# One mLSTM step at each of the third to eighteenth pairs, with the compressed branch spread out, in a hybrid mLSTM and sparse-attention layer

## The chip, the cores and the metric

The kernel runs on one core of a Trainium2 chip. The metric is the device time of one execution in microseconds (us). Three runs of the kernel before took 950.96, 950.26 and 944.68 us; the median is 950.26. Engines are named as the profile names them: PE is the matrix engine (PEld its weight loads), DVE the vector engine, ACT the scalar engine, POOL the general-purpose engine, SP the one that mostly issues transfers.

## The reference

One step of a layer with two groups of heads, in float32, for a prompt of 512 tokens and for 8 sequences of 4 new tokens each over a paged cache of 2048 positions. Only the prompt part between the first and the second projection matters here, condensed to:

```python
def hybrid_layer(x, ...):
    z = x @ w_in + b_in                       # q, k, v, gates of both groups of heads
    h, c_new, n_new, m_new = mlstm_chunkwise(q, k, v, i, log_sigmoid(f), c0, n0, m0)
    mix_m = sigmoid(m_o) * head_norm(h, mlstm_norm_w)
    o_c, o_s, o_w = nsa_attend(n_q, ...)      # compressed, selected, window
    g = sigmoid(n_g)
    mix_n = g[0] * o_c + g[1] * o_s + g[2] * o_w
    x1 = layer_norm(ALPHA * x + concat([mix_m, mix_n]) @ w_out)
    ...                                       # conv FFN, second layer_norm

def mlstm step(carry, chunk):                 # 8 heads of 64; c: 64 x 64 a head
    dmat = where(causal, b_t - b_s + i_s, -inf); w_intra = exp(dmat - m_t)
    a = w_intra * (q @ k.T)
    num = a @ v + (c @ q) * w_inter;  den = max(|sum(a) + w_inter * (n . q)|, exp(-m_t))
    h = num / den;  c_new = sc * c + (wk * v).T @ k

def nsa_attend, one query block:              # 8 heads in 2 groups of 4
    p_c = softmax(q @ k_cmp.T + bias)         # 16 blocks of 32 positions in the prompt
    p_s = softmax(q @ k_sel.T + bias);  p_w = softmax(q @ k_win.T + bias)
    o = p @ v                                 # for each of the three branches
```

## The kernel before

The whole layer is one program, written out by hand as one block of instructions for each engine; the order in the block is the order on the engine. Engines wait for each other by counting semaphores: `x.then_inc(np_s, 1)` on one, `wait_ge(np_s, m + 1)` on the other. Between dependent instructions of one engine stands `link` or `step` (L467), a wait of the engine for its own last instruction.

The change touches one stage, the prompt's attention and mLSTM, between the projection `w_in` (and the 8 sequences' own attention) ahead of it and the projection `w_out` behind it. The 512 query tokens lie in four tiles of 128 (`QT` = 4). The attention is worked through in 32 **pairs** (`PAIRS`, L48): pair m belongs to tile i = m//8, does the selected branch for c = m%8 below 4 and the window branch from 4 on, and takes one head of each of the two key groups (hence pair). Its keys are all up to the tile's end, so pairs 0 to 7 are 128 columns wide, 8 to 15 256, 16 to 23 384, 24 to 31 512. A pair goes through these hands:

- PE `scores_n` (L2213) into banks 0 and 1, which the trace names q like every bank;
- DVE `logits` (L1433, L1437): adds the bias, takes the maximum, into `pb`, which the trace names xt;
- ACT `probs` (L979): the exponentials with their sums;
- DVE `gated` (L1443, L1446): divides by the sum and multiplies by the gate;
- PE `transposed` (L2223) into banks 4 and 5, one pair later; ACT `probs_t` (L988) copies them to `ptb` (whi in the trace);
- PE `values_n` (L2195, in the helper `output`) adds probabilities times values into bank 6, where a tile's eight pairs and its compressed branch pile up before DVE's `mixed` (L1451) takes them out.

PE's loop (L2285 to L2303) lags: at pair m it does the scores of m, the values of m-3, the transposes of m-2. ACT's loop does the exponentials of m and then the copies of m-2.

The **compressed branch** is a chain once per tile, all 8 heads at once: PE `cmp_scores` (L2185), DVE `cmp_scores` (L1410 to L1414), ACT `cmp_exp` (L966), DVE `cmp_probs` (L1420 to L1424), PE `cmp_transposed` (L2191), ACT `cmp_probs_t` (L972), PE `cmp_values` (L2195 too). For tile 0 it stands ahead of and inside pairs 0 and 1, for a later tile in the pairs 3 to 5 of the tile before.

The **mLSTM** works on four rounds of 128 tokens. A round has four steps, on PE `exponents` (L2245), `states` (L2255, L2262), `scores` (L2271) and `values` (L2279), all in banks 2 and 3, and on DVE `decay` (L1458), `carry` (L1470 to L1476), `products` (L1481) and `divided` (L1489 to L1498), with one exponential of ACT (L1005) between the first and the third. The tiles of the DVE side are smem and zt in the trace. PE does a step at each even pair, DVE at each odd one, so a round takes a tile's eight pairs. Two steps for the norm of the heads (`centred_heads` L1507 and L1508, `head_variance` L1512 and L1513) follow on DVE during the next tile. POOL prepares the inputs of the rounds (L725, L741).

Ahead of pair 0, PE turns the token columns (the loop at L2160: 5 x 12 transposes into banks 4, 5 and 7, which ACT and DVE copy at L955, L957, L1391 and L1393), and then makes the compressed keys and values (L2171, L2172, copied at L962 and L1397).

Of the kernel before, what the change touches and what calls it, by code (L numbers as in the profile page):

```python
# [203 lines left out]
def layer(nc, a):  # L204
    with ExitStack() as ctx:
# [559 lines left out]
        def _(act):  # L765
# [186 lines left out]
            for i in range(QT + 1):  # L952
                n = 128 if i < QT else NS
                act.wait_ge(tok_t, 3 * i + 2)
                act.activation(tk[0:n, i, :], bank[5][0:n, :], ACT.Copy, scale=QS).then_inc(tok_k_ev, 1)  # L955
                act.wait_ge(tok_t, 3 * i + 3)
                act.activation(tkv[0:n, i, :, :].rearrange("p k c -> p (k c)"), bank[7][0:n, :],  # L957
                               ACT.Copy).then_inc(tok_k_ev, 1)


            act.wait_ge(np_kv, 1)
            act.activation(kcp, bank[6][:, 0:16], ACT.Copy).then_inc(np_kvs, 1)  # L962
# [27 lines left out]
            cmp_exp(0)  # L990
# [138 lines left out]
        def _(dve):  # L1129
# [257 lines left out]
            dve.wait_ge(prep, 3)  # L1387
            for i in range(QT + 1):
                dve.wait_ge(tok_t, 3 * i + 1)
                if i < QT:  # L1390
                    dve.tensor_copy(tv[:, i, :, 0:HD], bank[4].rearrange("p (h c) -> p h c", h=H)).then_inc(tok_v_ev, 1)  # L1391
                else:
                    dve.tensor_copy(tvs, bank[4][0:NS, :]).then_inc(tok_v_ev, 1)  # L1393


            dve.wait_ge(np_kv, 1)
            dve.tensor_tensor(vblk, bank[7][:, 0:HD].unsqueeze(1).broadcast_to([128, H, HD]),  # L1397
                              bc(k128("hblk"), HD), ALU.mult).then_inc(np_kvs, 1)
            dve.wait_ge(tb_in, 16)
            dve.wait_ge(np_z, 1)  # L1400

            def cmp_scores(i):
                n, x0 = 4 * i + 4, 415 - 128 * i
                if i == 1:
                    dve.wait_ge(tb_rest, 16)
                dve.wait_ge(np_cs, i + 1)
# [117 lines left out]
            cmp_scores(0)  # L1524
            for m in range(PAIRS + 1):
                i, c = m // 8, m % 8
                if c == 3 and i >= 1:
                    mixed(i - 1)
                if m < PAIRS:
                    logits(m)  # L1530
                if m == 0:
                    cmp_probs(0)
                if m >= 1:
                    gated(m - 1)
                if m < PAIRS and i + 1 < QT:
                    if c == 3:
                        cmp_scores(i + 1)
                    if c == 4:
                        cmp_probs(i + 1)
                if m % 2 == 1:  # L1540
                    mlstm[c // 2](i)
                elif c == 0 and i >= 1:
                    centred_heads(i - 1)
                elif c == 2 and i >= 1:
                    head_variance(i - 1)
            head_variance(QT - 1)
# [312 lines left out]
        def _(pe):  # L1859
# [292 lines left out]
            for i in range(QT + 1):  # L2152
                n = 128 if i < QT else NS
                for b, tiles, free, at in ((4, range(Z_MV, Z_MV + 4), tok_v_ev, i),
                                           (5, range(Z_MK, Z_MK + 4), tok_k_ev, 2 * i - 1),
                                           (7, (Z_CK, Z_CV, Z_SV, Z_WV), tok_k_ev, 2 * i)):
# [7 lines left out]
            pe.wait_ge(tok_v_ev, QT + 1)  # L2164
            pe.wait_ge(tok_k_ev, 2 * QT + 2)
            pe.wait_ge(g_col, 1)
            b7, b6 = bank[7], bank[6]
            for i in range(QT):
                for g in range(NG):
                    p = slice(64 * g, 64 * g + 64)  # L2170
                    pe.matmul(b6[p, 4 * i:4 * i + 4], tkv[:, i, 0, p], wkey[:, g, :], start=True, stop=True)  # L2171
                    mm = pe.matmul(b7[p, 0:HD], wrep[:, g, 16 - 4 * i:80 - 4 * i], tkv[:, i, 1, p], start=(i == 0), stop=(i == QT - 1))  # L2172
            mm.then_inc(np_kv, 1)
            pe.wait_ge(np_kvs, 2)
# [4 lines left out]
            def cmp_scores(i):  # L2179
                if i >= 1:  # L2180
                    pe.wait_ge(np_cv, i)
                for h in range(H):
# [15 lines left out]
            def cmp_values(i):  # L2198
                pe.wait_ge(np_cv, i + 1)
                if i >= 1:  # L2200
                    pe.wait_ge(np_mx, i)
                for j in range(GQ):
                    for h in (j, GQ + j):
                        mm = output(i, h, vblk[:, h, :], cpt, start=(j == 0))
# [22 lines left out]
            def values_n(m):  # L2227
                i, k, j = m // 8, m // 4 % 2, m % 4
                pe.wait_ge(np_te, NG * m + 2)
                for kk in range(i + 1):  # L2230
                    for g in range(NG):
                        mm = output(i, GQ * g + j, tkv[:, kk, 2 + k, 64 * g:64 * g + 64],
                                    ptb[:, m % 2, g, 128 * kk:128 * kk + 128], stop=(k == 1 and kk == i))
# [5 lines left out]
            def exponents(c):  # L2239

                pe.wait_ge(ml_r, c + 1)
                if c >= 1:
                    pe.wait_ge(ml_cb, c)
                for q in range(2):
# [39 lines left out]
            cmp_scores(0)  # L2284
            for m in range(PAIRS + LAG + 1):  # L2285
                i, c = m // 8, m % 8
                if m < PAIRS:
                    scores_n(m)
                if m == 1:
# [7 lines left out]
                if m < PAIRS and i + 1 < QT:  # L2297
                    if c == 3:
                        cmp_scores(i + 1)
                    if c == 5:  # L2300
                        cmp_transposed(i + 1)
                if m < PAIRS and m % 2 == 0:
                    mlstm[c // 2](i)  # L2303
# [263 lines left out]
```

## Time and profile before

| | |
|---|---|
| median of three runs | 950.26 us |
| the profiled execution, device time | 953.72 us |
| its span (first to last instruction) | 951.7 us |
| mean granted clock of TensorE | 0.929 |
| busy: PE, PEld, DVE, ACT, POOL | 869.8, 788.2, 593.6, 405.3, 135.3 us |

The clock of TensorE over the span, in 40 equal slices of 23.8 us and in tenths of full speed, reads 9999999888989569899669999999999999999997, where a 9 is 90% or more; its two levels are 1.2 and 2.4 GHz. The stage of the change lies in slices 13 to 19. A row of the timeline has the time of its start in the span, its duration, engine, line, operation, output and inputs, and how many instructions it stands for; in brackets the wait ahead of it and what ended that. In a row of the windows a busy time is the time in which an engine had at least one instruction running.

### The profile page before, as it was taken

How to read it: one execution, taken by the hardware profiler on the slowest of the kernel's cores; microseconds unless marked ns; L12 is line 12 of the kernel's file. 1: busy time of each engine (PE TensorE's matmuls, PEld its weight loads, DVE VectorE, ACT ScalarE, POOL GpSimd, SP SyncE). 2: the span in 40 equal slices, each digit the busy share in tenths (PEclk: the TensorE clock that was granted, in tenths of full speed). 3: DMA queues.
4: the chain of work that ended last, by engine and by line, in shares of the span. 5: the costliest groups of instructions: out<-in, count | busy, mean ns of one | idle time of the engine just before them, and what ended most of it. 6: DMA issues, size and time to landing. Idle time of an engine off the chain costs nothing.

```text
span 951.7 us, 20066 instructions
## 1 busy us (share of the span) xinstructions
PE 869.8 (91%) x7843; PEld 788.2 (83%) x7843; DVE 593.6 (62%) x1227; ACT 405.3 (43%) x769; POOL 135.3 (14%) x248
## 2 busy tenths in 40 slices
PE   6999988998898898896679999999999999999994
PEld 6998877876787665665558999999999999999993
DVE  4622346431424578687856858888888888746466
ACT  4333344544522335456113346555555555322223
POOL 2022214243352000000020001111111111000000
PEclk9999999888989569899669999999999999999997
DMA  9277787677556000000235222222222222232312
GB/s 318 72 216 227 250 283 225 190 233 211 155 174 222 1 1 2 1 2 7 95 119 204 90 67 89 84 80 84 87 89 90 89 90 78 79 97 79 97 57 94
DMA packets 54704, 112.46 MB, mean 118 GB/s; under 512 B 6969, under 2 KB 32346, under 8 KB 54162
## 3 DMA queue, kind: packets, MB, share of 16 engines
q1 hardware_dynamic: 46890, 90.54, 29.3%
q0 software_dynamic: 6528, 17.83, 6.1%
q10 hardware_dynamic: 1192, 2.81, 0.8%
q8 instruction: 62, 1.02, 0.4%
q14 instruction: 32, 0.26, 0.1%
HBM read 105.54 MB, written 12.40 MB: 124 GB/s over the span
## 4 chain that ended last, share of the span: by engine, by line
PE 78%; DVE 11%; DMA 4%; ACT 3%; issue 3%; another core or an unknown queue 0%; ACTq 0%; SPq 0%; POOLq 0%; POOL 0%; DVEq 0%
PE q L1876 31%; PE q L1874 29%; PE q L2195 2%; DMA wring<-in_w_out 2%; PE q L1938 2%; DMA arena<-in_pool 2%; DVE xt L1433 2%; PE q L1926 1%; PE q L1992 1%; PE q L2223 1%; PE q L2213 1%; ACT whi L988 1%; PE q L1949 1%; PE q L2160 1%; DVE xt L1446 1%
## 5 line engine op out<-in xcount | busy, mean ns | idle before, releaser
L498 DVE TENSOR_TENSOR wring_r<-wring,whi_r 128x1024 fp32r<-128x1024 f32 (+1 forms) x101 | 120.2, 1191 | 169.5 <-ACT whi_r L495 169.2
L1874 PE MATMUL q<-arena_r,whi_r 128*128 128x256 f32 x712 | 212.9, 299 | 13.5 <-DVE wring_r L498 11.2
L1876 PE MATMUL q<-arena_r,whi_r 128*128 128x288 f32 (+1 forms) x712 | 214.7, 301 | 0.0
L1876 PE MATMUL q<-arena_r,wring_r 128*128 128x288 f32 (+1 forms) x712 | 214.0, 301 | 0.0
L1874 PE MATMUL q<-arena_r,wring_r 128*128 128x256 f32 x712 | 203.2, 285 | 0.0
L495 ACT ACTIVATE whi_r<-wring 128x1024 fp32r<-128x1024 f32 (+1 forms) x101 | 104.3, 1033 | 211.3 <-PE q L1876 202.7
L1876 PE MATMUL q<-xt_r,whi_r 128*128 128x290 f32 (+1 forms) x552 | 166.2, 301 | 0.0
L1874 PE MATMUL q<-xt_r,whi_r 128*128 128x256 f32 x552 | 157.2, 285 | 0.0
L1874 PEld LDWEIGHTS q<-arena_r,whi_r 128*128 128x128 f32 x712 | 138.0, 194 | 22.9 <-DVE wring_r L498 8.9
L1876 PEld LDWEIGHTS q<-arena_r,whi_r 128*128 128x128 f32 x712 | 138.1, 194 | 0.1
L1874 PEld LDWEIGHTS q<-arena_r,wring_r 128*128 128x128 f32 x712 | 137.9, 194 | 0.0
L1876 PEld LDWEIGHTS q<-arena_r,wring_r 128*128 128x128 f32 x712 | 137.6, 193 | 0.0
L1874 PEld LDWEIGHTS q<-xt_r,whi_r 128*128 128x128 f32 x552 | 106.7, 193 | 0.0
L1876 PEld LDWEIGHTS q<-xt_r,whi_r 128*128 128x128 f32 x552 | 106.3, 193 | 0.0
L979 ACT ACTIVATE xt<-xt 128x128 f32<-128x128 f32 (+3 forms) x64 | 35.4, 554 | 55.5 <-DVE xt L1437 55.5
L553 POOL DMA_DIRECT2D arena<-in_pool x64 | 34.5, 538 | 133.6 <-PE q L1938 67.8
L823 ACT ACTIVATE mixt<-q 128x512 f32<-128x512 f32 x40 | 23.9, 597 | 68.6 <-PE q L1926 57.9
L1876 PE MATMUL q<-zt_r,whi_r 128*128 128x288 f32 x176 | 51.9, 297 | 0.0
L1874 PE MATMUL q<-zt_r,whi_r 128*128 128x256 f32 x176 | 49.1, 280 | 0.0
L760 POOL COPY smem<-zt 128x2 f32<-128x2 f32 x42 | 8.9, 211 | 278.4 <-ACT zt L1095 278.4
L2195 PEld LDWEIGHTS q<-whi,arena 128*64 128x64 f32 x320 | 19.1, 150 | 31.5 <-ACT whi L988 27.3
L581 POOL DMA_DIRECT2D arena<-in_pool x64 | 34.4, 537 | 54.2 <-issue 23.1
(446 smaller groups left out, 1570.8 us busy)
## 6 DMA issues: line engine op xcount, KB each, us to landing
wring<-in_w_up SPq DMA_DIRECT2D x42, 512.0 KB, 3.3
wring<-in_w_in SPq DMA_DIRECT2D x27, 512.0 KB, 5.2
arena<-in_pool SPq DMA_DIRECT2D x64, 192.0 KB, 3.6
arena<-in_pool POOLq DMA_DIRECT2D x64, 192.0 KB, 4.2
wring<-in_w_down SPq DMA_DIRECT2D x24, 448.0 KB, 3.3
arena<-in_pool SPq DMA_DIRECT2D x64, 64.0 KB, 2.3
arena<-in_pool POOLq DMA_DIRECT2D x64, 64.0 KB, 2.6
wring<-in_w_out SPq DMA_DIRECT2D x8, 512.0 KB, 10.9
```

Source lines behind the costliest of these rows:

```text
L495: return eng.activation(out, src, ACT.Copy)
L498: return eng.tensor_tensor(out, src, hi.bitcast(F32), ALU.subtract)
L553: eng.dma_start(pages[:, o % PAGE_RING, :], rows[k][:, 0:384]).then_inc(pg_land[o % PAGE_RING], 16)
L581: eng.dma_start(home[:, s, :], rows[s][:, 384:512]).then_inc(land, 16)
L823: act.activation(skt[i % SG], t, ACT.Copy).then_inc(nd_te, 1)
L979: act.activation(v, v, ACT.Exp, bias=mxs[:, 4 + slot, g:g + 1], accum_out=dens[:, slot, g:g + 1]).then_inc(np_e, 1)
L988: act.activation(ptb[:, m % 2, g, 0:w], bank[4 + g][:, 0:w], ACT.Copy).then_inc(np_te, 1)
L1433: ins = dve.tensor_tensor_reduce(out=pb[:, slot, g, 0:w], in0=bank[g][:, 0:w], in1=tb[:, GQ * g + j, 384 - 128 * i:512], scale=1.0, scalar ...
L1874: pe.matmul(out[:, 0, 0:HALF], w, x[:, 0:HALF], start=(kk == 0 and n == 0), stop=(end and n == 2))
L1876: mm = pe.matmul(out[:, 1, 0:width - HALF], w, x[:, HALF:width], start=(kk == 0 and n == 0), stop=(end and n == 2))
L1938: mm = pe.matmul(bank[4][32 * k:32 * k + 32, 128 * s + 64 * e:128 * s + 64 * e + 64], wslide[:, e, h, 12 - 4 * u:44 - 4 * u], pg, start=(i ...
L2195: return pe.matmul(bank[6][p, 128 * j:128 * j + 128], v, probs, start=start, stop=stop, skip_group_check=True)
```

## The change

Each part in words, and then the core of the diff.

- The token columns become functions. They are called inside pair 0 (three tiles) and pair 1 (two) behind the scores, on PE, ACT and DVE alike, and use banks 2, 3 and 6 in place of 4, 5 and 7. The compressed keys and values follow in pair 1 on PE, and their copies at pair 2 on ACT and DVE.
- One mLSTM step at each of the pairs 2 to 17 in place of one at every second pair of all 32: step (m-2)%4 of round (m-2)//4. On PE it stands right behind the scores of the pair and ahead of the values and transposes. ACT's exponential stands at m%4 = 3. The norm's two steps move to the pairs 6, 7, 10, 11, 14, 15, 18, 19.
- On ACT the copies of pair m-2 stand ahead of the exponentials of pair m.
- The compressed branch of a tile is spread over its own pairs: scores on PE at c = 3, DVE at 4, ACT at 5, DVE at 6, PE's transpose at 7, ACT's copy at c = 0 of the next tile, the values at c = 2 there. Since it now comes last into bank 6, the start of the sum moves from `cmp_values` to `values_n`.

```diff
 # ACT
             for m in range(PAIRS + LAG):
                 i, c = m // 8, m % 8
+                if m < 2:
+                    for n in ((0, 1, 2), (3, 4))[m]:
+                        token_columns(n)
+                if m == 2:
+                    act.wait_ge(np_kv, 1)
+                    act.activation(kcp, bank[6][:, 0:16], ACT.Copy).then_inc(np_kvs, 1)
+                if 2 < m < 4 * QT + 2 and m % 4 == 3:
+                    act.wait_ge(ml_x, (m - 3) // 4 + 1)
+                    act.activation(wx, wx, ACT.Exp).then_inc(ml_w, 1)
+                if m >= LAG:
+                    probs_t(m - LAG)
                 if m < PAIRS:
                     probs(m)
-                if m == 0:
-                    cmp_probs_t(0)
-                if c == 3 and i + 1 < QT:
-                    cmp_exp(i + 1)
-                if m >= LAG:
-                    probs_t(m - LAG)
-                if c == 5 and i + 1 < QT:
-                    cmp_probs_t(i + 1)
-                if m < PAIRS and c == 2:
-                    act.wait_ge(ml_x, i + 1)
-                    act.activation(wx, wx, ACT.Exp).then_inc(ml_w, 1)
+                if m < PAIRS and c == 5:
+                    cmp_exp(i)
+                if m >= 8 and c == 0:
+                    cmp_probs_t(i - 1)
 # DVE
-            for m in range(PAIRS + 1):
+            for m in range(PAIRS + 2):
...
-                if m >= 1:
+                if 1 <= m <= PAIRS:
                     gated(m - 1)
+                if m < 2:
+                    for n in ((0, 1, 2), (3, 4))[m]:
+                        token_columns(n)
+                if m == 2:
+                    dve.wait_ge(np_kv, 1)
+                    dve.tensor_tensor(vblk, bank[7][:, 0:HD].unsqueeze(1).broadcast_to([128, H, HD]),
+                                      bc(k128("hblk"), HD), ALU.mult).then_inc(np_kvs, 1)
+                if m < PAIRS and c == 4:
+                    cmp_scores(i)
+                if m < PAIRS and c == 6:
+                    cmp_probs(i)
+                if 2 <= m < 4 * QT + 2:
+                    mlstm[(m - 2) % 4]((m - 2) // 4)
+                if 6 <= m < 4 * QT + 6 and m % 4 == 2:
+                    centred_heads((m - 6) // 4)
+                if 6 <= m < 4 * QT + 6 and m % 4 == 3:
+                    head_variance((m - 7) // 4)
 # PE
             for m in range(PAIRS + LAG + 1):
                 i, c = m // 8, m % 8
                 if m < PAIRS:
                     scores_n(m)
+                if m == 0:
+                    for n in range(3):
+                        token_columns(n)
                 if m == 1:
-                    cmp_transposed(0)
+                    for n in range(3, QT + 1):
+                        token_columns(n)
+                    cmp_keys_and_values()
+                if 2 <= m < 4 * QT + 2:
+                    mlstm[(m - 2) % 4]((m - 2) // 4)
+                if m >= 8 and c == 2:
+                    cmp_values(i - 1)
                 if m >= LAG + 1:
-                    if (m - LAG - 1) % 8 == 0:
-                        cmp_values((m - LAG - 1) // 8)
                     values_n(m - LAG - 1)
                 if LAG <= m < PAIRS + LAG:
                     transposed(m - LAG)
-                if m < PAIRS and i + 1 < QT:
-                    if c == 3:
-                        cmp_scores(i + 1)
-                    if c == 5:
-                        cmp_transposed(i + 1)
-                if m < PAIRS and m % 2 == 0:
-                    mlstm[c // 2](i)
+                if m < PAIRS and c == 3:
+                    cmp_scores(i)
+                if m < PAIRS and c == 7:
+                    cmp_transposed(i)
```

How the instructions stand on **PE** from the scores of the third pair on, before (in these rows q0 stands for banks 0 and 1, q1 for 2 and 3, q2 for 4 and 5, q3 for 6 and 7):

```order
L2213 MATMUL q0<-zt 128x128 x2
L2223 MATMUL q2<-cst,xt 128x128 x2
L2255 MATMUL q1<-zt,arena 64x65 x8
L2213 MATMUL q0<-zt 128x128 x2
L2195 MATMUL q3<-xt 64x128 x8
L2195 MATMUL q3<-whi,arena 64x128 x2
L2223 MATMUL q2<-cst,xt 128x128 x2
L2185 MATMUL q3<-xt,zt 128x8 x8
L2213 MATMUL q0<-zt 128x128 x2
L2195 MATMUL q3<-whi,arena 64x128 x2
L2223 MATMUL q2<-cst,xt 128x128 x2
L2271 MATMUL q1<-zt 128x128 x8
```

The same three pairs on PE after the change (its scores are L2209, its transposes L2219, its values L2193, its mLSTM steps L2249, L2259 and L2275):

```order
L2209 MATMUL q0<-zt 128x128 x2
L2249 MATMUL q1<-mixt,gl 128x512 x2
L2219 MATMUL q2<-cst,xt 128x128 x2
L2209 MATMUL q0<-zt 128x128 x2
L2259 MATMUL q1<-zt,arena 64x65 x8
L2193 MATMUL q3<-whi,arena 64x128 x2
L2219 MATMUL q2<-cst,xt 128x128 x2
L2183 MATMUL q3<-xt,zt 128x4 x8
L2209 MATMUL q0<-zt 128x128 x2
L2275 MATMUL q1<-zt 128x128 x8
L2193 MATMUL q3<-whi,arena 64x128 x2
L2219 MATMUL q2<-cst,xt 128x128 x2
```

The rows of q1, the mLSTM, moved from behind the transposes of every second pair to a place between the scores (q0) and the values (q3) of each pair.

On **ACT**, around the first exponential of the mLSTM, before (L979 the exponentials of a pair, L988 the copies, L1005 the mLSTM, L966 the compressed branch):

```order
L979 ACTIVATE xt<-xt 128x128 x4
L988 ACTIVATE whi<-q2 128x128 x2
L1005 ACTIVATE smem<-smem 128x1024
L979 ACTIVATE xt<-xt 128x128 x2
L966 ACTIVATE xt<-xt 128x8x8
L988 ACTIVATE whi<-q2 128x128 x2
L979 ACTIVATE xt<-xt 128x128 x2
```

And after (L975 the exponentials, L984 the copies, L996 the mLSTM, L993 the copy of the compressed keys):

```order
L975 ACTIVATE xt<-xt 128x128 x2
L993 ACTIVATE xt<-q3 128x16
L984 ACTIVATE whi<-q2 128x128 x2
L975 ACTIVATE xt<-xt 128x128 x2
L996 ACTIVATE smem<-smem 128x1024
L984 ACTIVATE whi<-q2 128x128 x2
L975 ACTIVATE xt<-xt 128x128 x2
```

The copies of pair m-2 moved from behind the exponentials of pair m to ahead of them, and the mLSTM's exponential, where there is one, ahead of both.

## Rows read from the trace of the kernel before

**Rows 1.** Head of the profile's page.

```profile
span 951.7 us, 20066 instructions
```

**Rows 2.** Windows: stretch and length; busy PE, PEld, DVE, ACT, POOL; clock, DMA, GB/s.

```profile
292.40:304.00 11.60, 9.98 (x105) 8.70 (x105) 5.72 (x10) 5.59 (x11) 3.08 (x3) 1.00 0.96 372
304.00:309.69 5.69, 4.47 (x19) 2.69 (x19) 3.72 (x21) 1.40 (x7) 1.90 (x2) 0.56 0.01 2
309.69:332.25 22.56, 20.25 (x138) 15.65 (x138) 12.92 (x61) 8.32 (x38) 1.05 (x1) 0.58 0.01 1
332.25:366.44 34.19, 30.99 (x213) 21.44 (x213) 23.60 (x89) 13.60 (x52) 1.89 (x1) 0.70 0.00 1
366.44:374.15 7.71, 5.96 (x37) 3.13 (x36) 7.30 (x24) 3.44 (x13) 0.00 (x0) 1.00 0.00 0
374.15:434.13 59.98, 52.48 (x489) 37.24 (x489) 47.48 (x140) 33.50 (x88) 0.00 (x0) 0.94 0.01 1
434.13:446.37 12.24, 8.51 (x93) 6.28 (x92) 8.39 (x22) 5.84 (x11) 0.00 (x0) 1.00 0.01 1
sum 153.97, PE 132.64 PEld 95.14 DVE 109.14 ACT 71.69 POOL 7.92; mean PE 18.95 PEld 13.59 DVE 15.59 ACT 10.24 POOL 1.13
```

**Rows 3.** Waits in 292.40 to 446.37: engine, line, releaser: sum, times, longest.

```profile
PEld q L2195 <- ACT whi L988: 27.3, 20, 2.3
DVE xt L1433 <- PE q L2213: 18.9, 12, 2.8
```

**Rows 4.** Timeline of pair 30, 512 columns wide, at full clock.

```profile
429.24 1.06 ACT L988 ACTIVATE whi<-q 128x512 f32<-128x512 f32 x2
430.35 1.09 PE L2195 MATMUL q<-whi,arena 128*64 128x128 f32 x16 [0.97 <-ACT whi L988]
431.37 1.09 PE L2223 MATMUL q<-cst,xt 128*128 128x128 f32 x8
432.30 1.90 PE L2279 MATMUL q<-arena,smem 128*128 128x65 f32 x16
434.13 1.13 PE L2213 MATMUL q<-zt 64*128 64x512 f32 x4
```

**Rows 5.** Timeline of PE, steps at half clock.

```profile
313.33 0.80 PE L2213 MATMUL q<-zt 64*128 64x128 f32 x4
...
317.01 3.17 PE L2185 MATMUL q<-xt,zt 64*128 64x8 f32 x13
...
323.81 2.08 PE L2271 MATMUL q<-zt 64*128 64x128 f32 x16
...
343.59 1.98 PE L2262 MATMUL q<-zt 64*128 64x65 f32 x16
...
353.95 1.12 PE L2195 MATMUL q<-whi,arena 128*64 128x128 f32 x8 [1.52 <-ACT whi L988]
```

**Rows 6.** Windows of the tile smem (the mLSTM), and two lines of DVE's norm.

```profile
302.28:446.37 144.09, 7.59 (x64) 7.46 (x64) 22.47 (x31) 4.19 (x4) 0.00 (x0) 0.82 0.01 4
...
L1508 DVE SCALAR_TENSOR_TENSOR zt<-s,zt 128x512 f32<-128x512 f32 x4 | 2.8, 692 | 0.1
L1507 DVE TENSOR_REDUCE s<-zt 128x8 f32<-128x512 f32 x4 | 2.7, 677 | 0.0
```

**Rows 7.** Windows of 4 us each, where the granted clock rises.

```profile
324.00:328.00 4.00, 4.00 (x29) 3.11 (x31) 2.08 (x12) 1.10 (x7) 0.00 (x0) 0.50 0.01 2
328.00:332.00 4.00, 4.00 (x36) 3.17 (x34) 2.68 (x13) 1.69 (x9) 0.00 (x0) 0.93 0.00 0
```

**Rows 8.** Timeline of POOL and DVE, where they run at once.

```profile
307.72 1.89 POOL L725 TENSOR_TENSOR mixt<-gmx,cst 8x1024 f32<-8x1024 f32 x1 [4.05 <-PE q L2245]
...
308.66 0.97 DVE L1437 TENSOR_SCALAR xt<-xt 128x2 f32<-128x2 f32 x1
```

**Rows 9.** Timeline of PE, a pair 384 columns wide at full clock.

```profile
400.44 0.92 PE L2213 MATMUL q<-zt 64*128 64x384 f32 x4
401.28 0.88 PE L2195 MATMUL q<-whi,arena 128*64 128x128 f32 x12
```

More of the change, by code:

```diff
@@ L949, in _, with token_columns @@
                     decode_half(*half)
-            for i in range(QT + 1):
+            def token_columns(i):
                 n = 128 if i < QT else NS
                 act.wait_ge(tok_t, 3 * i + 2)
-                act.activation(tk[0:n, i, :], bank[5][0:n, :], ACT.Copy, scale=QS).then_inc(tok_k_ev, 1)
+                act.activation(tk[0:n, i, :], bank[3][0:n, :], ACT.Copy, scale=QS).then_inc(tok_k_ev, 1)
                 act.wait_ge(tok_t, 3 * i + 3)
-                act.activation(tkv[0:n, i, :, :].rearrange("p k c -> p (k c)"), bank[7][0:n, :],
+                act.activation(tkv[0:n, i, :, :].rearrange("p k c -> p (k c)"), bank[6][0:n, :],
                                ACT.Copy).then_inc(tok_k_ev, 1)
-            act.wait_ge(np_kv, 1)
-            act.activation(kcp, bank[6][:, 0:16], ACT.Copy).then_inc(np_kvs, 1)
             def cmp_exp(i):
@@ L1385, in _, with token_columns @@
                     gate_columns()
-            dve.wait_ge(prep, 3)
-            for i in range(QT + 1):
+            def token_columns(i):
                 dve.wait_ge(tok_t, 3 * i + 1)
                 if i < QT:
-                    dve.tensor_copy(tv[:, i, :, 0:HD], bank[4].rearrange("p (h c) -> p h c", h=H)).then_inc(tok_v_ev, 1)
+                    dve.tensor_copy(tv[:, i, :, 0:HD], bank[2].rearrange("p (h c) -> p h c", h=H)).then_inc(tok_v_ev, 1)
                 else:
[L1393 to L1400, printed above, removed]
+                    dve.tensor_copy(tvs, bank[2][0:NS, :]).then_inc(tok_v_ev, 1)
             def cmp_scores(i):
                 n, x0 = 4 * i + 4, 415 - 128 * i
-                if i == 1:
+                if i == 0:
                     dve.wait_ge(tb_rest, 16)
+                    dve.wait_ge(np_z, 1)
                 dve.wait_ge(np_cs, i + 1)
@@ L2151, in _, with token_columns @@
             pe.wait_ge(z_act, 13)
-            for i in range(QT + 1):
+            b7, b6 = bank[7], bank[6]
+            def token_columns(i):
                 n = 128 if i < QT else NS
-                for b, tiles, free, at in ((4, range(Z_MV, Z_MV + 4), tok_v_ev, i),
-                                           (5, range(Z_MK, Z_MK + 4), tok_k_ev, 2 * i - 1),
-                                           (7, (Z_CK, Z_CV, Z_SV, Z_WV), tok_k_ev, 2 * i)):
+                for b, tiles, free, at in ((2, range(Z_MV, Z_MV + 4), tok_v_ev, i),
+                                           (3, range(Z_MK, Z_MK + 4), tok_k_ev, 2 * i - 1),
+                                           (6, (Z_CK, Z_CV, Z_SV, Z_WV), tok_k_ev, 2 * i)):
                     if i >= 1:
@@ L2161, in _, with cmp_keys_and_values @@
                     mm.then_inc(tok_t, 1)
[L2164 to L2174, printed above, removed]
+            def cmp_keys_and_values():
+                pe.wait_ge(tok_v_ev, QT + 1)
+                pe.wait_ge(tok_k_ev, 2 * QT + 2)
+                pe.wait_ge(g_col, 1)
+                for i in range(QT):
+                    for g in range(NG):
+                        p = slice(64 * g, 64 * g + 64)
+                        pe.matmul(b6[p, 4 * i:4 * i + 4], tkv[:, i, 0, p], wkey[:, g, :], start=True, stop=True)
+                        mm = pe.matmul(b7[p, 0:HD], wrep[:, g, 16 - 4 * i:80 - 4 * i], tkv[:, i, 1, p], start=(i == 0), stop=(i == QT - 1))
+                mm.then_inc(np_kv, 1)
             def q_of(h, i):
@@ L2199, in cmp_values @@
                 pe.wait_ge(np_cv, i + 1)
-                if i >= 1:
-                    pe.wait_ge(np_mx, i)
                 for j in range(GQ):
                     for h in (j, GQ + j):
-                        mm = output(i, h, vblk[:, h, :], cpt, start=(j == 0))
+                        mm = output(i, h, vblk[:, h, :], cpt)
                 mm.then_inc(np_o, 1)
@@ L2232, in values_n @@
                         mm = output(i, GQ * g + j, tkv[:, kk, 2 + k, 64 * g:64 * g + 64],
-                                    ptb[:, m % 2, g, 128 * kk:128 * kk + 128], stop=(k == 1 and kk == i))
+                                    ptb[:, m % 2, g, 128 * kk:128 * kk + 128], start=(m % 8 == 0 and kk == 0),
+                                    stop=(k == 1 and kk == i))
                 mm.then_inc(np_pv, 1)
```

28 lines of the change are left out of this document (11 added, 17 removed).

## Prediction

> **What bounds the kernel now.** I read the busy time by stretch first, the waits second, and the timeline of one pair third. The span is 951.7 us [rows 1] and the device time of that execution 953.72, so 2.0 us lie around it. The change touches one stage alone, from 292.40 to 446.37 us; what stands ahead of it and behind it keeps its order. I cut the stage where the scores of a pair start on PE [rows 2]: 11.60 us before pair 0; pairs 0 and 1, 5.69; pairs 2 to 7 (128 columns), 22.56; pairs 8 to 15 (256), 34.19; pairs 16 and 17 (384), 7.71; pairs 18 to 30, 59.98; pair 31 with all that trails it, 12.24. The reader is to see that no engine is full. DVE has 109 us of work in 154, ACT 72 (the sum of that view) [rows 2], and PE reads as full partly because it runs at half clock: 0.56, 0.58 and 0.70 of the clock are granted in the first three stretches of pairs, against 1.00 and 0.94 later.
>
> So the stage is a loop of waits. The two that matter [rows 3]: PE's values wait for ACT's copies (27.3 us over 20 waits), and DVE's logits wait for PE's scores (18.9 over 12). The timeline of pair 30 shows the first one turning [rows 4]: ACT copies the turned probabilities of pair 28 only after it has done the exponentials of pair 30, from 429.24 to 430.30; PE starts its values at 430.35, turns the next pair, runs an mLSTM step of 1.90, and only at 434.13 come the scores on which logits, exponentials and the next copy depend. Whatever sits in that circle is paid on the clock of the wall.
>
> **The change, part by part.**
>
> *Start of the stage.* The turned token columns (60 transposes), the copies of them and the compressed keys and values are not removed: they go between the scores of pairs 0, 1 and 2. What leaves the path is the first compressed scores with their chain, and the two pairs that stood behind all this. Now pair 2's scores start at 309.69. After the change the stretch before them holds the 11.60 us less the compressed scores (some 1.6 us in it, half of the 3.2 below), plus two narrow score steps of at most 0.80 [rows 5] and waits where logits stand ahead of copies; I take these as even, so pair 2 starts at about 304.0. **Gain 5.7**; if none of the 5.69 us of pairs 0 and 1 were covered it would be 0.
>
> *Pairs 2 to 17* now take one mLSTM step each, instead of one in two. Before, they took 22.56 + 34.19 + 7.71 = 64.46 us. Two prices bound them after, and the clock picks between them.
>
> At full clock DVE sets the pace. It did 12.92 + 23.60 + 7.30 = 43.82 us in these pairs. One mLSTM round costs it (22.47 + 2.7 + 2.8) / 4 = 7.0 us [rows 6], and about two rounds move in: 14, or 15 with the small operations. 58.8 us of work at the density of DVE's densest stretch, 7.30 in 7.71 (0.947), is 62 us. So 2.4 less than now, although the work doubles: the slack that DVE has there is filled.
>
> At half clock PE sets it, since every step then doubles and the mLSTM step stands between a pair's scores and the previous pair's values. Rows at half clock [rows 5]: a step at 128 columns at most 0.80, at 256 columns 1.12; the mLSTM scores 2.08; half of a states step 1.98; the mLSTM values are only seen at full clock, 1.90 [rows 4], so between 1.9 and 3.8. I take 2.7 for a mean mLSTM step. Six narrow pairs at 2.1 for three steps (they overlap a little), ten wide ones at 3.4, sixteen steps at 2.7 and two compressed scores at 3.2 (3.17 is seen for 13 of 16 matmuls; the three without a record would add 0.7 at most) make 12.6 + 34 + 43.2 + 6.4 = 96 us. That is 31.5 more than now.
>
> With s the share of this work at half clock, the stretch takes 62 + 34 s. Before, the granted clock gives half-clock shares of 0.84, 0.60 and 0 in the three stretches, by time 0.61. I take 0.45, because of what PE did before the clock rose: from 324 to 328 it was busy for 4.00 of 4.00 us at 0.50, and in the next 4 us the granted clock is 0.93 [rows 7]. At half clock the new order leaves PE nothing to wait for, so such stretches should come more often. Cost at 0.45: 62 + 15.3 - 64.46 = **12.9 lost**.
>
> DVE's work meets POOL's there. POOL's 7.9 us of mLSTM preparation [rows 2] follow the rounds, so they come into pairs 2 to 17. While POOL ran 1.89 us from 307.72, a DVE operation on two columns took 0.97 us [rows 8]; I count 1 us for such meetings, as much as before, so nothing in the difference. The Trainium skill, GPSIMD Engine Reference, section 1 (Specifications), says that both engines share the SBUF interfaces and contend when DVE has two SBUF inputs or a two-port mode; by that alone up to POOL's whole 7.9 us could be added and the forecast would be 948 instead of 940. The row agrees that one operation pays, with 0.97 us at most.
>
> *Pairs 18 to 31* keep no mLSTM, and ACT now copies before its exponentials. That breaks the circle: the copy follows the transposes of the same PE step at once, and the values come one step later, behind the next scores, which last 1.13 [rows 4] against 1.06 for the copy. So PE's own steps set the pace. At 384 columns a step is 0.84 start to start (400.44 to 401.28) [rows 9], a pair 2.5; at 512 columns 1.02, 0.93 and 1.13 [rows 4], a pair 3.1. Six and eight of them: 39.8. Two compressed scores at 1.6 (half of 3.2) and two compressed values at 1.1 (16 matmuls, as in the 1.09 row of [rows 4]): 5.4. The tail stays 12.24 less the 3.1 that I have counted: 9.1. Sum 54.3 against 59.98 + 12.24 = 72.22. I leave 0.9 for waits on the copies of the output bank and take **17 gained**. What is late next is PE itself; ACT needs 33.50 us and DVE 47.48 in the first 59.98 of these, mLSTM included, so both have room.
>
> Sum: 5.7 - 12.9 + 17 = 9.8 less, or in general 25.1 - 34 s. 953.72 - 9.8 = 943.9 for a profiled execution. The timed runs have a median of 950.26, 3.5 below the profiled one; I take the same difference from it: 940.
>
> **The rivals.**
>
> *The clock holds* (s up to 0.1). For it: the stage's first 11.60 us ran at 1.00 with PE busy 9.98, and the pairs after it become denser. Against it: 0.56 came right behind. It gives 22 to 25 less: 925 to 928.
>
> *The clock stays at half* in pairs 2 to 17, and PE becomes the bound there. Place: between the scores of pairs 2 and 18. Price: 34 s. From s = 0.74 on it eats all of the 25.1; at s = 1 the change is 9 slower, 959; if the half clock then goes on through pairs 18 to 23, each costs up to 2.5 more, some 12 in all: 971. For it: half-clock shares of 0.84 and 0.60 in the same pairs now. Against: pairs 16 and 17 had 1.00, the later ones 0.94.
>
> *The circle stays* in pairs 18 to 31, because the copy then waits for the transposes instead of the exponentials, and only the seven mLSTM steps of about 1.9 leave: 13 instead of 17 and more of it lost in pairs 8 to 17. 5.7 - 12.9 + 13 = 5.8 less: 944.5. For it: DVE's waits for scores (18.9) are untouched by ACT's order. Against: the largest wait is the one on ACT.
>
> **How the numbers follow.** Forecast 0.48 (s from 0.2 to 0.7: 932 to 949, centre 940); clock holds 0.18; circle stays 0.12; clock at half 0.22, of which 0.10 stays below 960 and 0.12 goes beyond. The range 925 to 960 leaves out that 0.12 and some 0.08 of the first rival. One per cent, about what a measurement here can tell from no change, is 940.8 and 959.8. Below 940.8 lie half of the forecast (0.25), the holding clock (0.18) and a little of the third rival (0.02): 0.45. Above 959.8: 0.12. Between: 0.43.
>
> **What would show it.** Pair 2's scores start near 304 us (term one). Between the scores of pair 2 and of pair 18 lie 62 to 96 us, with DVE near 59 busy; the granted clock of that stretch gives s, and 77 us go with 0.45. From the scores of pair 18 to the copy of the last outputs lie about 55 us at 1.00, with PE's waits for ACT's copies nearly gone. If these waits stay near 27 us, the third rival holds. If the stage is shorter while pairs 2 to 17 take 90 us or more, my price of the second part is wrong; if DVE's busy time in the stage leaves 109 us by more than 3, the meetings with POOL are mispriced. A difference outside the stage that is more than 2 us would make the whole accounting wrong.

## The result, and the profile after

The changed kernel takes 940.37 us (median of 10 runs, 938.17 to 944.53) against 950.5 for the kernel before (10 runs): a ratio of 0.9911, 95% interval 0.989 to 0.9933. The forecast was 940. Its profiled execution has a device time of 938.17 and this head:

```profile
span 936.2 us, 20069 instructions
```

The same three cuts as in [rows 2], at the scores of pair 0, 2 and 18 and at the copy of the last outputs (in the kernel before, the first turned columns at 292.40 stand for pair 0). Columns: stretch, length, busy time of PE, PEld, DVE, ACT, POOL, granted clock, DMA share, GB/s.

```profile
287.26:298.55 11.29, 9.38 (x100) 7.92 (x100) 5.68 (x21) 6.93 (x18) 0.98 (x1) 1.00 0.99 381
298.55:376.99 78.44, 71.12 (x509) 50.29 (x507) 61.78 (x198) 26.67 (x100) 6.95 (x6) 0.72 0.01 1
376.99:433.06 56.07, 52.27 (x483) 36.21 (x482) 42.84 (x143) 37.76 (x99) 0.00 (x0) 0.97 0.01 1
sum 145.80, PE 132.77 PEld 94.42 DVE 110.31 ACT 71.36 POOL 7.92; mean PE 44.26 PEld 31.47 DVE 36.77 ACT 23.79 POOL 2.64
```

| part of the stage | before | forecast | after |
|---|---|---|---|
| start, up to pair 2 (A) | 17.29 | -5.7 | 11.29 (-6.0) |
| pairs 2 to 17 (B) | 64.46 | +12.9 | 78.44 (+14.0) |
| pair 18 to the last copy (C) | 72.22 | -17 | 56.07 (-16.2) |
| stage | 153.97 | -9.8 | 145.80 (-8.2) |

Each term stands within 1.1 us of its forecast. The two profiles differ by more, 15.5 us: 5.1 lie ahead of the stage (292.40 against 287.26) and 2.2 behind it, in code that the change leaves alone. The windows from 200 to 240 and from 260 to 280 us show where, first of before, then of after:

```profile
200.00:240.00 40.00, 36.76 (x472) 29.88 (x471) 9.07 (x15) 16.77 (x29) 14.95 (x28) 0.89 0.70 208
260.00:280.00 20.00, 18.67 (x191) 16.28 (x192) 6.33 (x13) 4.86 (x8) 8.34 (x14) 0.83 0.69 229
```

```profile
200.00:240.00 40.00, 37.29 (x512) 30.85 (x510) 9.28 (x16) 19.46 (x40) 15.55 (x29) 1.00 0.74 217
260.00:280.00 20.00, 19.11 (x229) 16.40 (x226) 3.15 (x7) 3.12 (x5) 14.04 (x17) 0.98 0.55 181
```

The granted clock ahead of the stage differs between executions, and the change has no part in that: in a second profile of the changed kernel (below) it is 0.89 and 0.84 in these two windows, and the stage begins at 291.81. Over all the runs below, the stage began between 283 and 292 us. So kernels are compared here by their medians and by the three parts of the stage, not by whole spans. One of the four runs of the kernel with columns ahead (944.21) counts as slow: it is in that kernel's median of 937.86 below, which is 935.59 without it, and not in its ratio.

The waits that answer to [rows 3], in the whole stage, and two that have grown:

```profile
DVE xt L1425 <- PE q L2209: 17.5, 16, 5.0
PEld q L2193 <- ACT whi L984: 7.5, 10, 1.0
PEld q L2259 <- DVE smem L1450: 4.7, 2, 4.4
...
PEld q L2283 <- DVE smem L1473: 4.0, 3, 2.1
```

PE's values hardly wait for ACT's copies any more: 7.5 us instead of 27.3. DVE's wait for the scores stays (17.5). What has grown are waits of the mLSTM's steps on PE for DVE: the states (L2259) for the decay (L1450), 0.9 us before, and the values (L2283) for the products (L1473), which had none. The longest, 4.2 us on the matmuls, is one event, in the timeline of DVE, POOL and PE (start, duration, engine, line):

```profile
299.64 1.04 DVE L1429 TENSOR_SCALAR xt<-xt 128x2 f32<-128x2 f32 x1
...
300.78 3.17 DVE L1438 TENSOR_SCALAR xt<-xt,gcol 128x128 f32<-128x128 f32 x2
...
304.47 1.21 DVE L1450 TENSOR_TENSOR smem<-q,cst 128x1024 f32<-128x1024 f32 x1
306.40 0.60 DVE L1438 TENSOR_SCALAR xt<-xt,gcol 128x128 f32<-128x128 f32 x2
```

```profile
297.57 3.08 POOL L741 TENSOR_TENSOR zt<-arena,emp 128x520 f32<-128x520 f32 x3 [11.11 <-issue]
300.84 1.89 POOL L725 TENSOR_TENSOR mixt<-gmx,cst 8x1024 f32<-8x1024 f32 x1 [0.18 <-PE q L2249]
302.81 1.05 POOL L741 TENSOR_TENSOR zt<-arena,emp 128x520 f32<-128x520 f32 x1
```

```profile
305.74 1.14 PE L2259 MATMUL q<-zt,arena 128*64 128x65 f32 x16 [4.19 <-DVE smem L1450]
```

The two columns of L1429 end at 300.68, as POOL's first run ends at 300.65; the two tiles of L1438, which take 0.60 us a moment later, take 3.17 and end at 303.95, as POOL's next run ends at 303.86. These operations took 3.4 us longer than usual, and PE, which had only the states to do, waited 4.2.

### The profile page after: what moved, and what is told of

Its sections match the earlier page's. It is cut to its first block, busy times and chain, and to the rows that moved or that the text cites. A ratio compares the mean times of both kernels' runs of the same rounds, so it can differ in the third digit from the quotient of the medians.

```text
span 936.2 us, 20069 instructions
## 1 busy us (share of the span) xinstructions
PE 863.5 (92%) x7843; PEld 780.6 (83%) x7843; DVE 595.0 (64%) x1227; ACT 405.0 (43%) x769; POOL 135.4 (14%) x248
## 4 chain that ended last, share of the span: by engine, by line
PE 73%; DVE 11%; DMA 6%; issue 5%; ACT 2%; POOLq 2%; SPq 1%; POOL 0%; ACTq 0%; DVEq 0%
PE q L1872 30%; PE q L1870 27%; DMA arena<-in_pool 4%; PE q L2209 2%; PE q L2193 2%; DMA wring<-in_w_out 2%; PE q L2219 2%; POOLq L517 1%; PE q L1934 1%; DVE xt L1425 1%; PE q L1922 1%; DVE xt L1438 1%; PE q L2283 1%; PE q L1945 1%; PE q L2183 1%
## 5 line engine op out<-in xcount | busy, mean ns | idle before, releaser
L1870 PE MATMUL q<-arena_r,whi_r 128*128 128x256 f32 x712 | 211.3, 297 | 12.9 <-DVE wring_r L498 10.6
L984 ACT ACTIVATE whi<-q 128x128 f32<-128x128 f32 (+3 forms) x64 | 24.8, 435 | 66.5 <-PE q L2219 66.4
L1093 ACT ACTIVATE zt<-cst,sm 128x512 f32<-128x512 f32 x42 | 30.5, 725 | 26.7 <-DVE cst L1790 26.7
```

The source lines that it names most:

```text
L984: act.activation(ptb[:, m % 2, g, 0:w], bank[4 + g][:, 0:w], ACT.Copy).then_inc(np_te, 1)
L1093: act.activation(u[:, 2:514], t[:, 0:T], ACT.Identity, bias=b, scale=-1.0)
L1870: pe.matmul(out[:, 0, 0:HALF], w, x[:, 0:HALF], start=(kk == 0 and n == 0), stop=(end and n == 2))
```

## The experiments

Unless said otherwise an edit is made to the changed kernel. A, B and C are the three parts, in us, cut in each profile as above; the clock is the one granted in B.

| kernel | median us | ratio to before (95%) | A | B (clock) | C | B + C |
|---|---|---|---|---|---|---|
| changed, again | 940.34 | 0.9893 (0.986 to 0.9926) | 11.29 | 79.41 (0.72) | 56.06 | 135.5 |
| ACT's order undone | 945.44 | 0.9958 (0.9932 to 0.9983) | 11.28 | 76.87 (0.71) | 60.52 | 137.4 |
| columns ahead again | 937.86 | 0.9898 (0.9847 to 0.9948) | 12.64 | 71.29 (0.81) | 54.98 | 126.3 |
| POOL later | 935.28 | 0.9848 (0.9818 to 0.9877) | 11.29 | 74.60 (0.75) | 54.96 | 129.6 |
| before, ACT's order only | 937.56 | 0.9854 (0.9817 to 0.9891) | 17.48 | 62.34 (0.72) | 65.79 | 128.1 |
| mLSTM at every 2nd pair | 930.34 | 0.9793 (0.9765 to 0.9822) | 11.29 | 57.30 (0.79) | 66.15 | 123.5 |
| mLSTM at pairs 16 to 31 | 940.18 | 0.988 (0.9854 to 0.9905) | 11.29 | 46.31 (0.74) | 87.14 | 133.5 |
| mLSTM behind transposes | 941.36 | 0.9876 (0.9821 to 0.9932) | 11.29 | 77.49 (0.76) | 60.31 | 137.8 |
| POOL later, 24 matmuls more | 937.39 | 0.9861 (0.9814 to 0.9908) | 11.29 | 75.01 (0.94) | 55.30 | 130.3 |
| every 2nd pair, POOL later | 927.66 | 0.9739 (0.9717 to 0.976) | 11.29 | 53.78 (0.81) | 68.92 | 122.7 |
| the same, 10 matmuls more | 932.42 | 0.9784 (0.9736 to 0.9831) | 11.29 | 56.26 (0.88) | 68.89 | 125.2 |

**The changed kernel again.**

> The changed kernel once more, to see which parts of the stage repeat. Forecast's reading: from the scores of pair 0 to those of pair 2 11.3 us, from pair 18 to the copy of the last outputs 56.1 us, both within 1 us of the first profile; only the part from pair 2 to pair 18 (78.4) moves, by 34 us times the change of its half-clock share. Rival: the first or third part moves by more than 2 us as well. Device time 936 to 945.

A repeats to 0.01 us and C too; B came out 1.0 longer. So A and C can be read from one profile, and B to about 1 us, as far as one repeat tells. A profile need not lie near its kernel's median: that of columns ahead is the execution of 928.59 us, 9.3 below the median, and that of the steps at pairs 16 to 31 is 7.0 below.

**ACT's order undone.**

```diff
+                if m < PAIRS:
+                    probs(m)
                 if m >= LAG:
                     probs_t(m - LAG)
-                if m < PAIRS:
-                    probs(m)
```

> ACT's exponentials of pair m stand ahead of the copies of pair m-2 again, all else as changed. Forecast (the circle on ACT is what the order broke): the copy comes after two exponentials of 0.7 us more, so a pair at 512 columns takes about 4.1 us instead of 3.1; from pair 18 to the last copy 66 us instead of 56, waits of PE's values for ACT's copies there 15 us or more instead of 9; time 950 to 953. Rival (the gain there came from the mLSTM steps that left, not from ACT's order): that part stays within 2 us of 56, time 940 to 943.

C grew by 4.45 us, less than half of the 10 that I expected, and the median by 5.1 to 945.44, where I had 950 to 953. B came out 1.6 shorter. The waits from pair 18 on show the circle itself, first here, then in the changed kernel:

```profile
PEld q L2193 <- ACT whi L984: 15.0, 11, 1.8
```

```profile
PEld q L2193 <- ACT whi L984: 7.5, 10, 1.0
DVE xt L1425 <- PE q L2209: 5.9, 7, 2.5
```

So the circle is real, but in the changed kernel, where no mLSTM step follows, it is worth 4.4 of the 16 us of C.

**The kernel before with ACT's order alone** (the same two calls exchanged there).

> The kernel before with one edit: ACT's copies of pair m-2 ahead of its exponentials of pair m. Forecast (the order alone is worth what undoing it cost the changed kernel, 4.5 us from pair 18 on, and as much again in pairs 8 to 17 at most): from pair 18 to the last copy 66 to 69 us instead of 72.2, from pair 2 to pair 18 60 to 64, time 942 to 946. Rival (the waits of the values for the copies, 27.3 us, are all on the path): those two parts together 20 us or more shorter, time 930 or less. Second rival (before, the mLSTM step at every second pair covered the copy anyway): 948 to 951.

A gain of 12.2 us in the median (949.71 for before in that comparison), and 8.4 in the stage (153.97 to 145.61), C 6.4 shorter and B 2.1: in the stage as much as the whole change, whose 8.2 ended at 145.80. B and C stand at the forecast's numbers (C 0.2 below them), far from the first rival's 20. The forecast of the time failed: 937.56 where I had 942 to 946. The other 3.8 us of the median no part of the stage shows; the code ahead of it varies by as much from run to run.

**Token columns ahead of pair 0 again.**

```diff
+            for n in range(QT + 1):
+                token_columns(n)
+            cmp_keys_and_values()
             for m in range(PAIRS + LAG + 1):
...
-                if m == 0:
-                    for n in range(3):
-                        token_columns(n)
-                if m == 1:
-                    for n in range(3, QT + 1):
-                        token_columns(n)
-                    cmp_keys_and_values()
```

(the same on ACT and DVE)

> Token columns and compressed keys and values stand ahead of pair 0 again on PE, ACT and DVE; the compressed branch stays spread. Forecast (overlap of the columns with pairs 0 and 1 gave half, the departed compressed scores the rest): pair 2's scores start 3 to 6 us later after the stage's first instruction than the 11.3 us, time 943 to 947. Rival (only the departed compressed scores gave the gain): at most 1.5 us later, time 940 to 942. In both the clock of pairs 2 to 17 may shift, which is read apart.

In A the rival holds: A is 1.35 us longer, not 3 to 6. The overlap of columns with pairs gave 1.35 of the 6.0 us. Where the other 4.65 lie shows when A is cut at the scores of pair 0:

```profile
283.13:292.29 9.16, 8.39 (x93) 7.26 (x93) 3.74 (x8) 5.41 (x10) 0.98 (x1) 1.00 1.05 403
292.29:295.77 3.48, 0.98 (x11) 0.60 (x8) 2.71 (x12) 1.08 (x6) 2.10 (x3) 1.00 0.45 177
```

Against the 11.60 and 5.69 of [rows 2], 2.4 us are gone ahead of pair 0, where the first compressed scores stood, and 2.2 in pairs 0 and 1. The rest of the compressed chain left those two pairs, but so did PE's first mLSTM step, which stands at pair 2 now: its share of the 2.2 is moved into B and not saved, and how large it is was not tried. B fell by 7 in this profile. POOL's work met the pairs elsewhere here, and the states waited 1.7 us at most. The median lies below both forecasts.

**POOL's later work behind the first carry.**

```diff
+                if i == 2:
+                    pool.wait_ge(ml_ce, 1)
                 if i >= 2:
                     masked_rows(i)
```

> POOL's masked rows of round 2 and weighted values of rounds 2 and 3 wait until DVE has done the first carry; nothing else moves. If POOL's work is what held DVE up in pair 2: DVE's scaling of two 128x128 tiles there takes 0.6 us instead of 3.17, its negation 0.17 instead of 1.04, PE's states wait for decay about 1 us instead of 4.2, and pair 18 starts at least 3 us sooner after pair 2: 75 us or less. If that stall is also what let the clock fall, the half-clock share falls too and the part takes 62 to 70 us, time 925 to 932. Rival (DVE was late for another reason): the durations stay, time 940.

```profile
302.81 1.04 DVE L1431 TENSOR_SCALAR xt<-xt 128x2 f32<-128x2 f32 x1
...
303.96 0.60 DVE L1440 TENSOR_SCALAR xt<-xt,gcol 128x128 f32<-128x128 f32 x2
```

```profile
300.75 3.08 POOL L741 TENSOR_TENSOR zt<-arena,emp 128x520 f32<-128x520 f32 x3 [11.11 <-issue]
308.03 1.89 POOL L725 TENSOR_TENSOR mixt<-gmx,cst 8x1024 f32<-8x1024 f32 x1 [4.20 <-DVE zt L1464]
310.00 1.05 POOL L741 TENSOR_TENSOR zt<-arena,emp 128x520 f32<-128x520 f32 x1
```

With POOL's later work moved to where DVE waits for PE, the same scaling takes 0.60 us, and the states wait 1.62 instead of 4.19. B is 3.8 shorter, the median 5 below the changed kernel. POOL's hold of DVE is shown. The two columns (L1431 here) still took 1.04 us, where I expected 0.17: POOL's first run, which the edit leaves in place, ended with them at 303.83. That the stall let the clock fall is not shown: it fell all the same, 6.1 us into B (at 307.8) instead of 3.3 (at 301.9).

**One mLSTM step at every second pair.** This undoes what the change is named for and keeps the rest.

```diff
-                if 2 <= m < 4 * QT + 2:
-                    mlstm[(m - 2) % 4]((m - 2) // 4)
+                if 2 <= m < 8 * QT + 2 and m % 2 == 0:
+                    mlstm[(m - 2) // 2 % 4]((m - 2) // 8)
```

(on PE and DVE; ACT's exponential at m%8 = 3, the norm's steps at m%8 = 2 and 3 from m = 10 on)

> The changed kernel with one mLSTM step at every second pair from pair 2 to 32 (as dense as before), the exponential of ACT and the two norm steps moved with it; token columns, ACT's order and the spread compressed branch as changed. Forecast by its terms (crowding the steps cost 12.9 us ahead of pair 18 and gave 13 behind it): pair 2 to 18 about 65 us, pair 18 to the last copy 69, the sum 134 as now (134.5), time 938 to 943. Rival (crowding the steps at half clock cost more than it gave back at full clock): pair 2 to 18 below 60, sum 126 to 130, time 932 to 936. Second rival (crowding them is what gains): sum 140 or more, time 946 or more.

The first rival holds, beyond its range: eight steps less take 21.1 us from B, and eight more add 10.1 to C.

```profile
297.97:355.27 57.30, 50.44 (x374) 35.28 (x371) 45.11 (x169) 25.44 (x100) 6.94 (x6) 0.79 0.01 2
355.27:421.42 66.15, 62.86 (x618) 45.39 (x618) 59.31 (x172) 39.15 (x100) 0.00 (x0) 1.00 0.01 1
```

In C a step costs 10.1 / 8 = 1.3 us, at a clock of 1.00. In B it costs 2.6. The time at half clock in B is (1 - 0.72) / 0.5 x 78.4 = 43.9 us in the changed kernel and 24.1 here: 19.8 us less. If PE set the pace through all of that time, so that only half of the work got done in it, that is 9.9 of the 21.1; the other 11.2 are 1.4 a step. This is an estimate from the granted clocks, and where PE did not set the pace the clock's part is smaller.

**All sixteen steps at pairs 16 to 31**, one each (the same code with m - 16).

> All sixteen mLSTM steps at the pairs 16 to 31, one each, where the clock was full in every run; the rest as changed. If the steps cost by the clock under which they run (1.5 us each behind pair 18, up to 3.7 ahead of it): pair 2 to 18 42 to 50 us, pair 18 to the last copy 55 + 14 x 1.5 = 76 to 80, sum 118 to 128 against 134.5 of the change, time 924 to 934. Rival (crowding itself is the cost, at any clock, since the step stands between scores and values): behind pair 18 85 us or more, sum 132 or more, time 938 or more.

The rival holds. C is 87.14 against 54.96 without any step (POOL later): 32.2 us for 14 steps, 2.3 each, against 1.3 at every second pair. The clock has a part in it: it was 1.00 there without the steps and is 0.92 with them, which is (1 - 0.92) / 0.5 x 87.14 = 13.9 us at half clock and, by the same estimate, up to 7.0 of the 32.2; without them a step is 1.8. PE's waits there name the other reason:

```profile
PEld q L2283 <- DVE smem L1473: 5.4, 3, 2.7
PEld q L2259 <- DVE smem L1450: 5.2, 3, 2.9
...
PEld q L2275 <- DVE zt L1468: 2.9, 2, 1.5
```

With steps at every second pair no row of this kind comes to more than 0.2 us in B, where the changed kernel has 4.7 and 4.0 (4.4 of the 4.7 are the event with POOL; with POOL later 2.1 and 3.9 are left). At every pair the next step on PE needs what DVE made in the same pair behind logits and scaling. At every second pair a whole pair lies between.

**The mLSTM step behind the transposes** of its pair on PE, as before the change.

> The changed kernel with its one mLSTM step a pair behind the pair's transposes and compressed branch on PE, where before had it, instead of between scores and values; all else as changed. If the place costs (a step that waits for DVE holds up the pair's values and transposes behind it): pair 2 to 18 68 us or less instead of 78.4, time 930 or less. Rival (the crowding costs, since a round's next step comes one pair after DVE's part of the last one, wherever it stands in the pair): pair 2 to 18 within 4 us of 78, time 938 to 942.

The rival holds: B 77.49 and a median of 941.36, as in the changed kernel. Where the step stands in its pair does not matter for B; how close the steps follow does. C came out 4.2 us longer, at a clock of 0.92 against 0.97.

**Matmuls that compute nothing that is used**, on top of POOL later: four ahead of the first states and two ahead of each step of pairs 2 to 11 (128x128 by 256 columns).

Two of them in the timeline of PE, ahead of the first exponents:

```profile
301.53 1.13 PE L2247 MATMUL q<-zt,cst 128*128 128x256 f32 x4
302.59 1.98 PE L2260 MATMUL q<-mixt,gl 40*128 40x512 f32 x4
```

```diff
+            def filler(bk, n):
+                for _ in range(n):
+                    pe.matmul(bank[bk][:, 0:256], ident, zt[:, Z_MK, 0:256], start=True, stop=True,
+                              skip_group_check=True)
```

> The kernel with the later POOL work, and matmuls added that compute nothing that is used (128x128 by 256 columns): four ahead of the first states' wait, two ahead of each mLSTM step of pairs 2 to 11, 24 in all. They add at least 24 x 0.45 = 11 us of PE time at full clock. Theory (the clock sets the price of pairs 2 to 17, 62 us at full and 96 at half): if they hold the granted clock at 1.0 there, the part takes 62 to 68 us instead of 74.6 although PE has more to do, time 923 to 930. Rival (PE's own work is the limit whatever the clock): the part grows by 8 us or more, time 943 or more. If the clock still falls to half, the part grows by up to 20 us and the test says nothing on the first.

Two of them take 1.06 us, so the 24 take up to 12.7. The clock rose to 0.94 in B, and B stayed at 75.01, 0.4 more than without them. Neither expectation holds as written: if all the matmuls lay on the path, the clock gave back what they cost, no more. Taken without their 12.7 us, 62.3 are left, beside the 62 that I had for full clock. That they all lay on the path was not tried; if they did not, B takes near 75 us at full clock as well, and the clock is not what prices it. That they did is likely: PE stood idle for 4.6 us of B here and for 4.7 without them (75.01 less 70.38 busy, 74.60 less 69.87), so there was little idle time for them to fill.

**Every second pair with POOL later, and the same with ten such matmuls.**

> mLSTM at every second pair, and POOL's masked rows of round 2 with the weighted values of rounds 2 and 3 behind the first carry: the two edits that gained, joined. If DVE's hold by POOL is what made PE's values of pair 0 wait 3.15 us for DVE's compressed values there, that wait goes: pair 2 to 18 53 to 56 us instead of 57.3, time 926 to 929. Rival (the clock takes it back, or POOL's work meets DVE elsewhere at the same cost): 57 or more, time 930 to 934.

> mLSTM at every second pair and the later POOL work, with ten added matmuls (128x128 by 256 columns, 0.53 us each at full clock) whose results are not used: four ahead of the first values, three ahead of the states of rounds 0 and 1. If they hold the granted clock at 1.0 from pair 3 to 12: pair 2 to 18 48 to 53 us instead of 53.8, time 923 to 927. Rival (they cost what they take, or the clock falls all the same): 55 to 62 us, time 929 to 936.

The two edits that gained, joined, give 927.66 us, 2.6% below before and the fastest version here. B is 3.5 shorter than with POOL as it was; B and time lie in the forecast's ranges, and the wait of PE's values for DVE went from 3.15 to 0.58 us. C came out 2.8 longer with a short spell of half clock (0.95 against 1.00). With the ten matmuls the rival holds: they raised B's clock from 0.81 to 0.88 and lost 2.5 us of B.

## Why the prediction was right, point by point

**Start of the stage (5.7 forecast, 6.0 measured).** The size is right, its mechanism only in part. I had the 5.69 us of pairs 0 and 1 covered by the token columns, and the 1.6 of the compressed scores spent on narrow scores and waits. But the overlap gives only 1.35. The other 4.65 come also without it, 2.4 ahead of pair 0 and 2.2 in pairs 0 and 1, and in the 2.2 is a step of the mLSTM that I did not count as leaving. So the agreement within 0.3 us is in part luck.

**Pairs 2 to 17 (12.9 lost, 14.0 measured).** The two prices together fit; neither was seen alone, as no run had its B at one clock. Put the half-clock time of B over 96 us and the rest over 62: the changed kernel gives 43.9 / 96 + 34.5 / 62 = 1.01, POOL later 0.99, columns ahead 1.00, ACT's order undone 0.99, the step behind the transposes 1.04. The one run near full clock, with 24 matmuls more, gives 1.16, and 0.95 if their 12.7 us are taken off as time at full clock. As a share of the work s is (78.44 - 62) / 34 = 0.48, and by the clock alone 43.9 / 96 = 0.46, where I took 0.45. The 0.61 that I set beside it is a share of time; by the same two prices it is 0.50 of the work. My ground for that share was wrong, though. I had argued that half clock with PE busy 4.00 of 4.00 us would rise soon [rows 7]. The changed kernel has seven such windows in a row at 0.50 (the first and the last of them, and the next):

```profile
306.55:310.55 4.00, 3.94 (x24) 3.19 (x22) 0.80 (x3) 1.47 (x7) 0.00 (x0) 0.50 0.01 2
...
330.55:334.55 4.00, 4.00 (x29) 3.23 (x27) 3.82 (x14) 1.21 (x6) 0.00 (x0) 0.50 0.00 0
334.55:338.55 4.00, 4.00 (x30) 2.85 (x26) 3.06 (x10) 1.58 (x7) 0.00 (x0) 0.82 0.00 0
```

That the share came out near 0.45 is luck. The price of 62 at full clock also hid a cost: it took DVE's work as if it could be packed, without the waits of one step for the next that crowding brings. So a sum that fits does not show that DVE's work is the limit at full clock.

**DVE and POOL ("so nothing in the difference").** This step failed. The meeting cost DVE 3.4 us (1.04 and 3.17 against 0.17 and 0.60), PE's states waited 4.2, and moving POOL's later work gave 3.8 us of B back. I had read one operation of 0.97 us [rows 8] as its price and missed what the row says: that operation, from 308.66, ended as POOL's did at 309.61, so its length was set by how much of POOL's run was left. I also left out the next meeting there, with POOL's 1.05 us from 309.69:

```profile
309.74 1.34 DVE L1446 TENSOR_SCALAR xt<-xt,gcol 128x128 f32<-128x128 f32 x2
```

So before, these two operations paid 1.5 us (0.80 and 0.74), and the difference is about 1.9 us of DVE. DVE's busy time in the stage, which was to show a wrong price by moving more than 3 us from 109, came to 110.31: that sign stayed silent although the price was wrong. The Trainium skill, Trainium Architecture — The Big Picture, section What this means for kernel authors, calls the shared port pair of the two engines an exclusive lock and not a split of bandwidth. The rows agree: three times a DVE operation ended within 0.1 us of POOL's run.

**Pairs 18 to 31 (17 gained, 16.2 measured).** PE's own steps set the pace: a pair at 512 columns takes 3.1 us (419.00 to 422.11). The sum was right, its account was not given: 4.4 us are ACT's order, undone in the changed kernel (6.4 when done alone in the kernel before), and seven mLSTM steps left, 8.8 us at the 10.1 / 8 that a step costs in C with one at every second pair; the last 2.9 were not taken apart. The third rival gave 13 to these seven steps, at 1.9 each; they cost 1.3. It fell, since the waits went from 27.3 to 7.5.

**The total.** The stage lost 8.2 us in one profile and 7.2 in the second (146.76). The medians differ by 10.1. The 2 to 3 us between them no part of the stage shows; they may be the scatter ahead of it, and that stays open. By the ratio of 0.9911 the gain is 8.5 us, and its interval reaches from 6.4 to 10.5, so those 2 to 3 us are not established either. That the forecast of 940 met the median of 940.37 to 0.4 us is therefore in part luck: the forecast for a profiled execution, 943.9, met 938.17 in one and 943.87 in the other. The prediction's last sign, a difference of more than 2 us outside the stage, did appear (7.3 in the first pair of profiles). It was set too tight: two profiles of the changed kernel alone start the stage 4.6 us apart.

So the change is 1% faster by its other edits. ACT's order alone gives as much as all of it or more (0.9854 against 0.9911), and the crowded mLSTM steps cost 10 us (940.34 against 930.34). The spread compressed branch was never undone alone, so what it gives is not shown.

## What to carry to other kernels

Split a change into its edits before believing its sign: two calls in another order on one engine, done alone, gave as much here as the whole change, and the edit that names the change cost twice what it gained (21.1 us of B for 10.1 of C). Work on one engine that waits for another's part of the same chain needs distance, so spread such a chain rather than crowd it. And a sum that comes out right says little of its terms until each has been undone alone.

## What the runs showed of the hardware

- Some of DVE's operations on SBUF waited until POOL's run of TENSOR_TENSORs had ended: a TENSOR_SCALAR on 128x2 elements took 1.04 us instead of 0.17, two on tiles of 128x128 together 3.17 instead of 0.60. Others did not wait: an operation that reads PSUM and SBUF (L1425) took its usual 0.29 us at 299.09, in the middle of POOL's run from 297.57, and a TENSOR_REDUCE of 128x512 in SBUF (L1499) its usual 0.67 at 326.20, inside POOL's 1.89 from 325.10.
- PE at half clock, busy for 28 us without a gap of note (3.94 of the first 4 us, 4.00 of each 4 us behind it), stayed at half clock (0.50 in all seven windows).
- The same code ahead of the stage takes up to 9 us more or less from execution to execution (the stage starts from 283.1 to 292.4 us). The granted clock differs with it: from 260 to 280 us it was 0.83 in the profile of before, 0.84 and 0.98 in the two of the changed kernel.
